# Expert 0's tokens found without the ranks, and the router applied to the scaled residual ahead of the norm

## What was changed

The residual times the modulation's scale (and the norm's weight) is written half by half, `x1 * a2`, and transposed before the norm's factor is known. The router's weights, padded to 32 columns, are applied with the weights stationary, in four partial sums that a second small matmul adds up; the norm's factor multiplies the logits, and the shift's own logits, computed once from a copy of the shift loaded feature by feature, are added. `h2` itself is finished beside this and stored. Since expert 0 has rank 0, its place for a token is its count of earlier tokens: one comparison gives `at0`, five bfloat16 matmuls give its tokens, and the first gather uses them. The lists of all other tiles (`slot_values`) and the spreading of the gates (`spread_values`) move behind the first and second unit of the experts; the loop count is read behind the units.

```diff
+            def turn_half(j, h):
+                pe.wait_ge(s_ua, 2 * j + h + 1)
+                for k in range(4 * h, 4 * h + 4):
+                    mm = pe.transpose(psb[4 + h][:, (k % 4) * P:(k % 4 + 1) * P],
                                       h2bufs[j % 2][:, k * P:(k + 1) * P], ident)
                 mm.then_inc(s_h2t, 1)
+            def sum_logits(o, part):
+                return pe.matmul(o, part, cst[:, C_STACK:C_STACK + E], start=True, stop=True)
+            def shift_logits():
+                pe.wait_ge(s_wr, 48)
+                for k in range(KT):
+                    g = k % AG
+                    mm = pe.matmul(psb[7][g * TU:(g + 1) * TU, 256:258], wrt[:, k, :], b2f[:, :, k],
+                                   start=(k < AG), stop=(k >= AG))
+                mm.then_inc(s_lpt, 1)
+                pe.wait_ge(s_lpc, 1)
+                pe.wait_ge(s_x1, 1)
+                for c in range(2):
+                    sum_logits(psb[6][:, 128 + c * E:128 + (c + 1) * E], lgb[:, c:c + 1].to_broadcast([P, P]))
+            def logit_parts(j):
                 pe.wait_ge(s_h2T, 2 * (j + 1))
+                pe.wait_ge(s_lpc, j + 1)
                 for k in range(KT):
-                    mm = pe.matmul(psb[6][:, j * E:(j + 1) * E], h2T[:, k, :], wrt[:, k, :],
-                                   start=(k == 0), stop=(k == KT - 1))
-                mm.then_inc(s_lg, 1)
+                    g = k % AG
+                    mm = pe.matmul(psb[7][g * TU:(g + 1) * TU, 0:P], wrt[:, k, :], h2T[:, k, :],
+                                   start=(k < AG), stop=(k >= AG))
+                mm.then_inc(s_lpt, 1)
+            def logits(j):
+                pe.wait_ge(s_lpc, j + 2)
+                sum_logits(psb[6][:, j * E:(j + 1) * E], lgp).then_inc(s_lg, 1)
...
+            for j in range(1, NJ):
+                pe.wait_ge(s_x1, 2 * j - 1)
+                project_part(j, 0, 1)
+                project_part(j, 0, 0).then_inc(s_op, 1)
+                if j == 1:
+                    shift_logits()
+                    turn_half(0, 0)
+                turn_half(j - 1, 1)
+                pe.wait_ge(s_x1, 2 * j)
+                project_part(j, 1, 1)
+                project_part(j, 1, 0, range(0, 4))
+                logit_parts(j - 1)
+                turn_half(j, 0)
+                project_part(j, 1, 0, range(4, 8)).then_inc(s_op, 1)
+                logits(j - 1)
+            turn_half(NJ - 1, 1)
+            logit_parts(NJ - 1)
+            logits(NJ - 1)
...
-            pe.wait_ge(s_pos, 1)
-            for i in range(2 * NJ):
-                mm = pe.matmul(psb[5][:, 0:2 * MAX_TILES], at_pos[:, i, :], in_tile[:, i, :, :],
...
+            pe.wait_ge(s_at0, 1)
+            for j in range(NJ):
+                mm = pe.matmul(psb[5][:, 0:2], at0[:, j, :], tokb[:, 2 * j:2 * j + 2],
+                               start=(j == 0), stop=(j == NJ - 1))
+            mm.then_inc(s_tk0, 1)
...
+                if v == 0:
+                    slot_values()
+                if v == 1:
+                    spread_values()
...
+            for c in range(2):
+                act.dma_start(b2f[:, c, :], ada_rows[1, c].rearrange("(k p) -> p k", p=P),
+                              allow_slow_non_contiguous=True).then_inc(s_wr, 16)
...
+            pool.wait_ge(s_rt0, 1)
+            gather(idx[:, 1:2], 0, 4)
+            pool.wait_ge(s_rt, 1)
             for q, (t, size) in enumerate(TILES):
+                if q == 0:
+                    continue
...
-                step(stt(h2bufs[j % 2], x1[:, j, :], r, a2row[:, cd, :], ALU.mult, ALU.mult))
-                tt(h2bufs[j % 2], h2bufs[j % 2], b2row[:, cd, :], ALU.add).then_inc(s_h2, 1)
+                    tt(h2bufs[j % 2][:, cols], x1[:, j, cols], a2row[:, cd, cols], ALU.mult).then_inc(s_ua, 1)
...
+            dve.wait_ge(s_rk, 1)
+            step(stt(in_first.unsqueeze(2), within[:, :, 0:1], 1.0,
+                     onehotb.rearrange("p (j e) -> p j e", e=E)[:, :, 0:1], ALU.add, ALU.mult))
+            tt(at0, over(in_first, P), across(cst[:, C_POS:C_POS + P], NJ), ALU.is_equal).then_inc(s_at0, 1)
...
+            dve.wait_ge(s_tk0, 1)
+            step(dve.tensor_copy(parts, psb[5][:, 0:2]))
+            step(stt(parts[:, 0:1], parts[:, 1:2], float(P), parts[:, 0:1], ALU.mult, ALU.add))
+            dve.tensor_copy(idx[:, 1:2], parts[:, 0:1]).then_inc(s_rt0, 1)
```

More of the change, by code:

```diff
@@ L323, in trunk_kernel @@
         s_h2 = sem("h2_ready")
+        s_ua = sem("residual_halves_scaled")
+        s_lpt = sem("logit_parts_ready")
+        s_lpc = sem("logit_parts_copied")
         s_h2s = [sem(f"h2_stored_{i}") for i in range(2)]
@@ L327, in trunk_kernel @@
         s_lg = sem("logits_ready")
-        s_wr = sem("router_weights_loaded")
+        s_wr = sem("router_weights_and_shift_loaded")
         s_lm = sem("logits_shifted")
@@ L333, in trunk_kernel @@
         s_rt = sem("routing_ready")
+        s_at0 = sem("first_expert_positions_ready")
+        s_tk0 = sem("first_expert_tokens_summed")
+        s_rt0 = sem("first_expert_tokens_ready")
         s_zero = sem("unfilled_slot_rows_cleared")
-        s_pos = sem("slot_positions_ready")
+        s_pos = sem("slot_positions_then_owners_ready")
         s_tk = sem("slot_tokens_summed")
@@ L340, in trunk_kernel @@
         s_lrel = sem("loop_slots_used")
-        s_own = sem("owners_ready")
         s_xg = [sem(f"tokens_gathered_{i}") for i in range(2)]
@@ L352, in trunk_kernel @@
         s_yo = sem("expert_outputs_copied")
-        s_g2 = sem("gate2_rows_loaded")
+        s_g2 = sem("gate2_and_final_norm_rows_loaded")
         s_rep = sem("slot_values_spread")
@@ L362, in trunk_kernel @@
         s_fo = sem("final_output_ready")
-        s_ost = [sem(f"outputs_stored_{i}") for i in range(2)]
-        s_fn = sem("final_norm_loaded")
+        s_ost = sem("outputs_stored")
         x1 = xs
@@ L377, in trunk_kernel @@
         h2bufs = [h2buf0, h2buf1]
-        wrt = gtf[:, D:D + P].rearrange("p (k e) -> p k e", e=E)
+        wrt = gtf[:, D:D + 2 * P].rearrange("p (k e) -> p k e", e=2 * E)
+        b2f = btf[:, D:D + 2 * KT].rearrange("p (c k) -> p c k", c=2)
+        lgp = btf[:, D + 16:D + 16 + P]
+        lgb = btf[:, D + 16 + P:D + 18 + P]
+        lgc = btf[:, D + 18 + P:D + 18 + P + 2 * E]
         h2T = gtf[:, 0:D].rearrange("p (k t) -> p k t", k=KT)
@@ L399, in trunk_kernel @@
         ri = sb("ri", [P, 64], I32)
-        idx = sb("idx", [P, 2], I32)
+        idx = ri[:, 62:64]
         token_of = sb("token_of", [P, MAX_TILES + 1], I32)
@@ L405, in trunk_kernel @@
         n_sh, n_ex = rw_a[:, 0:80], rw_a[:, 80:160]
-        at_pos = zf[:, 2 * D:2 * D + 2 * NJ * P].rearrange("p (i n) -> p i n", n=P)
-        in_tile = zf[:, 3328:3328 + 4 * NJ * MAX_TILES].rearrange("p (i a n) -> p i a n", a=2, n=MAX_TILES)
+        at_pos = zf[:, 3 * D:3 * D + 2 * NJ * P].rearrange("p (i n) -> p i n", n=P)
+        in_tile = uf[:, 4 * D:4 * D + 4 * NJ * MAX_TILES].rearrange("p (i a n) -> p i a n", a=2, n=MAX_TILES)
+        at0 = uf[:, 4 * D + 600:4 * D + 600 + NJ * P // 2].bitcast(BF16).rearrange("p (j n) -> p j n", n=P)
+        tokb = sb("tokb", [P, 2 * NJ], BF16)
         onehotb = maskb[:, 0, 0:NJ * E]
@@ L491, in slot_free @@
                     sp.wait_ge(s_dn, LAST_V[n] + 1)
-            sp.wait_ge(s_own, 1)
+            sp.wait_ge(s_pos, 2)
             sp.wait_ge(s_xg[0], 16)
@@ L510, in _ @@
                 sp.wait_ge(s_fo, j + 1)
-                sp.dma_start(y_out[j * P:(j + 1) * P, :], x1[:, j, :]).then_inc(s_ost[j % 2], 16)
-            sp.wait_ge(s_ost[0], 48)
-            sp.wait_ge(s_ost[1], 32)
+                sp.dma_start(y_out[j * P:(j + 1) * P, :], x1[:, j, :]).then_inc(s_ost, 16)
+            sp.wait_ge(s_ost, 16 * NJ)
             sp.wait_ge(s_sout, 32)
@@ L813, in _ @@
                         turn_y(k // 4 - 1)
[L815 to L820, removed]
             pe.wait_ge(s_yp, 2 * NJ)
@@ L834, in turn_h2 @@
                                       h2bufs[j % 2][:, k * P:(k + 1) * P], ident)
                 mm.then_inc(s_h2t, 1)
-            def router(j):
-                if j == 0:
-                    pe.wait_ge(s_wr, 16)
+            def sum_logits(o, part):
[11 more added lines that the diff above has]
+                    sum_logits(psb[6][:, 128 + c * E:128 + (c + 1) * E], lgb[:, c:c + 1].to_broadcast([P, P]))
@@ L853, in _ @@
-            turn_h2(NJ - 1)
-            router(NJ - 1)
+                    g = k % AG
[5 more added lines that the diff above has]
+                sum_logits(psb[6][:, j * E:(j + 1) * E], lgp).then_inc(s_lg, 1)
+            project_part(0, 0, 0).then_inc(s_op, 1)
+            project_part(0, 1, 0).then_inc(s_op, 1)
@@ L858, in _, with slot_values, spread_values @@
                 for i in range(j + 1):
-                    pe.matmul(psb[0][:, j * E:(j + 1) * E], strictb[:, :] if i == j else onesb[:, :],
```

(159 more changed lines are left out.)

1 line of the change is left out of this document (removed).

## The program it belongs to

```python
x = x + gate1 * mix                                        # mix = [y, u] @ w_out
h2 = rmsnorm(x, norm2_w) * (1.0 + scale2) + shift2
x = x + gate2 * routed_moe(h2, w_router, router_bias, w_gate, w_up, w_down)

def routed_moe(...):                                       # t: the 640 rows of h2
    probs = softmax(t @ w_router)                          # 16 experts in 4 groups
    sel = probs + router_bias
    # best group by the sum of its two largest, then the two largest within it
    # combine: the two probabilities, scaled to sum 1
    g, u = t @ w_gate[e], t @ w_up[e]
    out = sum_e (silu(g) * u * combine[e]) @ w_down[e]
```

## Baseline

| what | value |
|---|---|
| median of 3 runs | 971.63 us |
| the profiled execution | 972.18 us, span 970.0 us |
| TensorE matmuls busy | 861.0 us (89%) |
| VectorE busy | 397.0 us (41%) |
| ScalarE busy | 160.8 us (17%) |
| mean granted TensorE clock | 0.952 |
| share of the chain that ended last: TensorE / VectorE | 56% / 10% |

### One profiled run, no edit

How to read it: one execution, slowest core, us unless ns; L and a number is a source line. 1 busy time by engine, 2 the same in 40 slices (tenths; PEclk the granted TensorE clock), 3 DMA queues, 4 the chain that set the end, 5 groups by cost and what they waited for, 6 DMA issues and landing times.

```text
span 970.0 us, 18589 instructions
## 1 busy us (share of the span) xinstructions
PE 861.0 (89%) x8001; PEld 492.1 (51%) x8001; DVE 397.0 (41%) x758; ACT 160.8 (17%) x362; POOL 210.7 (22%) x253
## 2 busy tenths in 40 slices
PE   1899999999899999999999992499999899999950
PEld 1556555555554555554454542355555455555520
DVE  1330003634674599883332346422222223222217
ACT  4121001211232222220000102011111011111112
POOL 0169999500142333330000000100000000000012
PEclk9999999999899999999999995599999999999985
DMA  9932754970310000268000004199999999998427
GB/s 347 420 155 96 302 211 174 319 273 1 130 44 1 1 1 1 84 262 328 22 23 0 22 22 141 59 395 417 410 390 351 354 400 382 401 402 339 172 69 278
DMA packets 39729, 198.84 MB, mean 205 GB/s; under 512 B 4768, under 2 KB 14176, under 8 KB 22624
## 3 DMA queue, kind: packets, MB, share of 16 engines
q1 hardware_dynamic: 22032, 162.82, 42.4%
q0 software_dynamic: 6224, 22.55, 6.7%
q10 hardware_dynamic: 11392, 12.29, 3.8%
HBM read 175.59 MB, written 22.05 MB: 204 GB/s over the span
## 4 chain that ended last, share of the span: by engine, by line
PE 56%; DVE 10%; DMA 3%; issue 2%; POOL 1%; ACT 1%; ACTq 0%; POOLq 0%; DVEq 0%
PE bank L889 18%; PE bank L789 14%; PE bank L902 9%; PE bank L653 6%; DMA slot_out<-yT 2%; PE bank L879 2%; PE bank L894 1%; DVE ex L1562 1%; PE bank L691 1%; DVE xs L1615 1%; DVE xs L1924 1%; PE bank L842 1%; POOL ex L1373 1%; DVE ex L1578 1%; PE bank L755 1%
## 5 line engine op out<-in xcount | busy, mean ns | idle before, releaser
L581 PE MATMUL bank<-hT,ring 128*128 128x512 f32 (+1 forms) x640 | 179.0, 439 | 2.9 <-DMA ring<-w_ring 2.9
L581 PEld LDWEIGHTS bank<-hT,ring 128*128 128x128 f32 x640 | 95.9, 193 | 73.8 <-issue 69.9
L1382 POOL DMA_INDIRECT yT<-h_dram,token_of x17 | 16.6, 977 | 419.3 <-PE bank L879 231.4
L1848 DVE TENSOR_TENSOR bcT<-bcT,bank 128x128 f32<-128x128 f32 x51 | 14.6, 287 | 171.9 <-ACT bcT L1199 171.9
L653 PE MATMUL bank<-ring,hT 128*128 128x512 f32 x160 | 76.9, 616 | 4.5 <-DVE ex L1586 2.2
L889 PE MATMUL bank<-ex,yT 128*32 128x256 f32 x1216 | 74.8, 389 | 0.9 <-DVE yT L1844 0.9
L889 PE MATMUL bank<-ring,yT 128*32 128x256 f32 x1248 | 75.1, 381 | 0.0
L789 PE MATMUL bank<-ring,yT 128*128 128x512 f32 x160 | 70.2, 593 | 0.8 <-DVE yT L1624 0.8
L1373 POOL TENSOR_TENSOR ex<-ex,dts 128x512 f32<-128x512 f32 x40 | 44.2, 1106 | 101.6 <-ACT ex L1128 101.5
L889 PEld LDWEIGHTS bank<-ex,yT 128*32 128x32 f32 x1216 | 37.6, 112 | 27.5 <-issue 2.6
L889 PEld LDWEIGHTS bank<-ring,yT 128*32 128x32 f32 x1248 | 37.9, 110 | 25.4 <-issue 0.3
(11 more groups left out here) (294 smaller groups left out, 1204.0 us busy)
## 6 DMA issues: line engine op xcount, KB each, us to landing
ex<-w_exp SPq DMA_DIRECT2D x36, 1024.0 KB, 15.4
ring<-w_exp SPq DMA_DIRECT2D x36, 1024.0 KB, 15.1
ring<-w_ring SPq DMA_DIRECT2D x13, 2048.0 KB, 10.6
yT<-w_late SPq DMA_DIRECT2D x16, 1024.0 KB, 6.5
hT<-w_exp SPq DMA_DIRECT2D x12, 1024.0 KB, 13.8
uT<-w_exp SPq DMA_DIRECT2D x12, 1024.0 KB, 16.3
slot_out<-ex POOLq DMA_DIRECT2D x13, 512.0 KB, 16.8
ex<-x SPq DMA_DIRECT2D x5, 512.0 KB, 8.2
```

The source lines that it names most:

```text
L581: mm = pe.matmul(o, w[:, k, (f % 4) * P:(f % 4 + 1) * P], hT[:, k, lo:hi], start=(k == 0), stop=(k == KT - 1))
L1382: pool.indirect_dma_start(xg[b][0:size * TU, :], None, h2_dram, bass.IndirectOffsetOnAxis(ap=numbers, axis=0), bounds_check=TOK - 1, oob_i ...
```

## On the chip

Change in run time: -1.5%.

The changed kernel takes 957.31 us, the median of 4 runs (956.12 to 958.94), beside 971.81 us of the kernel before (970.47 to 973.38): a ratio of 0.9848, with a 95% interval of 0.9831 to 0.9866. The forecast was 960 us, so the fall is 14.5 us where 11.4 us had been summed. The profiled span went from 970.0 to 954.7 us.

A forecast was written before the change was run, and what follows sets the result against it. The bound was the chain of waits between output projection and expert matmuls, TensorE nearly idle: 19.5 us earlier, 14.5 after give-backs, less added work, summed as 971.6 - 11.4, about 960 us; range 953 to 967, chance 0.88 faster.

The forecast's parts named there:

- 14.5 less 2, 1 and 0.7: Gain left after give-backs, less the shift's logits (2 us), a sum per tile (1) and the late loop count (0.7).
- 19.5 less the full 4.52 and 1.03: First gate/up matmul 19.5 us earlier, less slot products (up to 4.52 us) and spreading (1.03) between expert units; stated as 14.5.
- TensorE stays busy from the first gate/up matmul, so what shortens the stretch in front reaches the end: Between output projection and expert matmuls TensorE is nearly idle; shortening this stretch should reach the end, first gate/up 19.5 us earlier.
- Logits 5 us sooner: From last half residual to logits: 13.8 us today, an estimated 9 us with the norm off the path, so 5 gained.
- Tokens of the first gather about 2.5 us behind the counts in place of some 18: Expert 0's tokens follow the counts by two small operations, five bfloat16 matmuls and three copies: about 2.5 us, not some 18.
- The shift's logits and the partial sums cost 3 us in front: Work added in front: about 2 us for the shift's logits and 1 us for a sum per tile.
- Lists and spreading, moved between the units, give back 5 us: Slot products (up to 4.52 us) and spreading (1.03 us) now stand between units of expert matmuls, leaving 14.5 of 19.5 us.
- The second expert's weights land just ahead of TensorE: The second expert's weights start about 2 us earlier than today and still land just ahead of TensorE.
- The loop count, read late, 0.7 us: Reading the loop count late was counted as 0.7 us of added cost.
- A late shift could hold TensorE for 15 us: Strongest way to slower: shift fetched in four-byte pieces lands late, holding TensorE 15 us before the second tile, giving 975 us.

## Review

### Why the prediction was right, and where its sum was off

The main cause of the gain is the early first gather. With it alone, and the router and norm of before, the kernel took 959.72 us beside 970.95; counted from the first projection matmul, which takes out the scatter of the untouched stage ahead, it saved 12.29 us. With the new router alone it took 962.18 us, and saved 6.06 us by the same count. Both together save 14.33 us, not 18.35.

That the total came so near is in part luck. The first gate/up matmul (the experts' first) was to come 16.5 us earlier, 19.5 less 3 us of added work in front, and counted from the first projection matmul it came 21.09 us earlier. Behind it 5.7 us were to be given back; 6.94 us were, but only 3.13 us by the lists and spreading that were named, and most of the rest by waits and a clock that were put at nothing. The terms do not add up as written, either: 14.5 less 2, 1 and 0.7 is 10.8, not 11.4, and 19.5 less the full 4.52 and 1.03 is 13.95, not 14.5.

- **TensorE stays busy from the first gate/up matmul, so what shortens the stretch in front reaches the end.** Right in direction, too simple in size. The first gate/up matmul came 47.51 us behind VectorE's copy of the last projection half before and 26.57 us after, 20.94 us less; 6.94 us of it did not reach the last unit.
- **Logits 5 us sooner.** 6.06 us: from that copy to VectorE's first work on the logits it is 13.77 us before and 7.71 after.
- **Tokens of the first gather about 2.5 us behind the counts in place of some 18.** Right. From the end of the counting matmuls to the written token numbers it is 17.36 us before (601.34 to 618.70 us) and 2.41 after (594.56 to 596.97). From the choice of the experts to the gather's issue it is 20.01 us before (600.39 to 620.40 us) and 4.31 after (593.62 to 597.93).
- **The shift's logits and the partial sums cost 3 us in front.** This step failed: it left out what the router's new form saves. The projection stage takes 140.97 us after and 141.12 before. The shift's logits hold TensorE for about 1 us (474.20 to 475.26 us), but with 32-column weights held in the array and the tokens streaming, a tile's router takes 0.64 us and its sum 0.29, where it took 1.85 us; a whole tile's step went from 30.13 to 29.29 us. The Trainium skill, in TensorEngine Tiling (Array Packing), section When to Use Tiling, names this swap with four column tiles for a streamed side 32 wide. Here that side was 16 wide, padded to 32, and the trace agrees that the swap is faster, by 1.85 us against 0.64, or 0.93 with the sum.
- **Lists and spreading, moved between the units, give back 5 us.** Mis-sized: TensorE takes 2.71 us more up to the transpose in the middle of its first unit, and 0.42 us more from there to that of the second. The lists' matmuls take 2.44 us there, at a granted clock of 1.00, and took 4.52 us in the idle stretch, at 0.50.
- **The second expert's weights land just ahead of TensorE.** This step failed. They start 7.2 us earlier (620.46 against 627.69 us), but TensorE's first gate/up matmul starts 22.06 us earlier, and TensorE gives 1.63 us back between the second and the fifth of its units of 32 tokens. It stands idle there for 1.42 us until the weights land. These loads had been held until the second gather, which fetches the tokens of the next tile, had landed. Without that one wait the loss was gone; the kernel took 952.98 us, beside 956.76 for the changed kernel, with runs that overlap.
- **Not in the prediction:** 1.68 us near 740 us. TensorE waits 2.85 us for VectorE, which waits for an old store; the kernel before has the same wait (2.83 us). In both profiles of the changed kernel the granted clock then fell, in the second to 0.62 and 0.53 of full over 740 to 744 us, that is mostly the 1.2 GHz level. In the kernel before, and with either half alone, it stayed at 1.00. The two waits, after and then before:

```profile
738.99 0.33 PE L935 MATMUL bank<-cst,bcT 128*128 128x128 f32 x1 [2.85 <-DVE bcT L1932]
```

```profile
756.27 0.33 PE L894 MATMUL bank<-cst,bcT 128*128 128x128 f32 x1 [2.83 <-DVE bcT L1848]
```

- **The loop count, read late, 0.7 us.** Not seen as such. The changed kernel loses 0.48 us in the first unit behind it, but with the gather alone the count is read as late and 0.02 us is lost, and with the weights no longer held it is 0.07 us.
- **A late shift could hold TensorE for 15 us.** It did not come: the shift's matmuls start with no idle time in front of them.

That the two halves overlap is shown; why is shown only in part. On top of the gather, the router's 6.06 us leave 2.04: 1.03 go to a longer wait for weights (1.63 against 0.60 us), 1.68 to the clock near 740 us, 0.47 to a slower first unit, 0.48 to the first unit behind the loop count, and some 0.4 to small differences. The longer wait does not come from weights that start no sooner: with the router added to the gather, TensorE's first gate/up matmul comes 5.67 us earlier and the weights start 5.30 us earlier, counted from the first projection matmul. From that start to the piece that TensorE waited for it then takes 16.13 us, beside 15.00 with the gather alone, and what slowed it stays open. Of these losses only the wait for weights was tested by a run; that the clock's fall follows from the change and is not a matter of where in time the wait falls stays open.

### What to carry to other kernels

When a list is needed in order, ask which part of it is fixed in advance: expert 0 was always first, so its tokens needed only a count, and 16 us of ranking moved behind work that could already start. Then follow the engine that was freed: a load that used to have slack can now be met too early, and here one that was held back behind an unrelated gather cost 1.6 us, which went when one wait was taken out. Two shortenings of the same chain should be timed alone and together, from a row that neither touches, before their gains are added.

### What the runs showed of the hardware

- The same wait of TensorE, for VectorE and an old store, had two outcomes: after 2.65 us (with the weights not held for the second gather) and 2.85 us (the changed kernel, in both profiles) the granted clock fell, to 0.50 to 0.85 over 740 to 744 us; after 2.83 us (the kernel before), 2.73 (gather alone) and 2.30 (router alone) it stayed at 1.00. So the length of the idle time alone does not decide it. The Trainium skill, in TensorE: Matmul & The Clock Gate, Part 1, says that the watch on the engine's activity runs freely and is not aligned to the kernel; that fits, but no run here shows it as the cause.
- The end of the untouched first stage scattered over 6.3 us between executions (434.54 to 440.81 us), more than most of the terms discussed here.
- The shift, fetched in pieces of one element by two loads, goes with 2,080 more packets of the ScalarE queue on the profile page (13,472 against 11,392). The two loads landed in a median of 5.9 us; issued 33 us ahead of their use (441.50 against 474.20 us), they held up nothing: the shift's first matmul starts with no idle time in front of it.
